# Hybrid decoder block on 8 cores: the mixer's program order, DRAM-cast attention weights, interleaved folds, and FFN tiles taken into attention's ring

### What does this kernel compute?

```python
for l in range(DEPTH):                          # DEPTH = 1
    h = rmsnorm(x, norm_mix_g[l])               # x (16, 2048, 1024)
    u = h @ w_in[l]                             # 1024 -> 1536
    u_conv, u_pool = u[..., :1024], u[..., 1024:]
    # A: GLU -> causal depthwise conv, width 31 -> layernorm over 512 channels -> silu
    y_conv = conformer_conv_mixer(u_conv, ...)
    # B: 4 groups of 128 channels, trailing mean over 2/4/8/16 positions minus self,
    #    per-group 128x128 linear map, per-channel scale
    y_pool = pooling_mixer(u_pool, pool_w[l], pool_scale[l])
    x = x + jnp.concatenate([y_conv, y_pool], -1) @ w_out[l]
    h = rmsnorm(x, norm_xattn_g[l]); mem_n = rmsnorm(mem, norm_mem_g[l])   # 256 memory tokens
    x = x + memory_cross_attention(h, mem_n, w_q[l], w_kv[l], w_o[l])      # 4 heads of 256
    h = rmsnorm(x, norm_ffn_g[l])
    # up 1024 -> 2*2816, causal depthwise conv width 3, silu(gate) * val, down 2816 -> 1024
    x = x + conv_ffn(h, w_up[l], ffn_dw_w[l], ffn_dw_b[l], w_down[l])
return rmsnorm(x, norm_final_g)
```

### What was edited?

The mixer's streams are reordered on all engines: the SiLU of block `it-2` goes between the tanh calls of iteration `it`, the transposes of the next block from the GLU part to the pool part of the projection, SyncE issues both layout changes at the start of an iteration, before the loads and stores of x. w_k, w_q, w_v and w_o are cast DRAM to DRAM in iterations 1 to 4 and loaded as bf16 by SyncE at the end. The last two output projections are put between the key projection and the folds. The second sequence's fold of w_o comes after the transposes of attention's first tiles. FFN's first four tiles are taken by attention's loop as tiles 32 to 35. At the start a narrow part of `vecs` is loaded first, and w_out and pool_w later. Some buffers move (VW, hT2, xb, the wup ring), so that their new neighbours in time don't overlap them.

```diff
@@ tensor: the mixer's input projection
-                    if b + 1 < NB:
-                        transposes("mix", (b + 1) * 4 + c)
                 for g in range(4):
...
                     mms(bk[:], [(w_in[:, 8 + g, k, :], h[:, k, :]) for k in range(KD)]).then_inc(*m_pool.ev((b, g)))
+                    if b + 1 < NB:
+                        transposes("mix", (b + 1) * 4 + g)
@@ tensor: order of the phases
-            for it in range(NB + 2):
-                if it < NB:
-                    stage1(it)
-                if it == NB:
-                    for i in range(4):
-                        transposes("mem", i)
-                if 1 <= it <= NB:
+            for it in range(NB):
+                stage1(it)
+                if it >= 1:
                     conv(it - 1)
-                if it == NB + 1:
-                    keys()
                 for g in range(8):
+                    if g == 7 and it >= 1:
+                        stat(it - 1)
                     if it >= 2:
                         wout(it - 2, g)
-                    if g == 4 and 1 <= it <= NB:
-                        stat(it - 1)
-                if 1 <= it <= NB:
+                if it >= 1:
                     poolproj(it - 1)
+            for i in range(4):
+                transposes("mem", i)
+            conv(NB - 1)
+            keys(NB - 1)
+            for g in range(8):
+                wout(NB - 2, g)
+            poolproj(NB - 1)
             fold_q()
+            for g in range(8):
+                wout(NB - 1, g)
             values()
-            fold_o()
+            fold_o(0)
             for i in range(4):
                 transposes("att", i)
+            fold_o(1)
             scores(0)
             for t in range(NTILE):
...
-                if t + 4 < NTILE:
-                    transposes("att", t + 4)
+                if t + 4 < NTILE + 4:
+                    transposes(*ahead(t + 4))
                 probs_t(t)
             att_out(NTILE - 1)
-            for i in range(4):
-                transposes("ffn", i)
@@ scalar
+            for it in range(NB):
                 for c in range(4):
+                    tanh(it, c)
+                    if it >= 2 and c in (1, 2):
+                        silu(it - 2, c - 1)
+                for g in range(4):
                     if it + 1 < NB:
-                        normed("mix", (it + 1) * 4 + c, xin[:, c, :])
-                    if it < NB:
-                        tanh(it, c)
-                for g in range(4):
-                    if it < NB:
-                        upool(it, g)
...
+                        normed("mix", (it + 1) * 4 + g, xin[:, g, :])
+                    upool(it, g)
...
                     pscale(it - 1)
-                    silu(it - 1)
@@ vector
-                        if g == 4:
-                            lnstat(it - 1, 0)
-                        if g == 5:
-                            lnstat(it - 1, 1)
-                        if g == 6:
-                            lnapply(it - 1, 0)
-                        if g == 7:
-                            lnapply(it - 1, 1)
...
+                if it >= 1:
+                    lnstat(it - 1, 1)
+                    lnapply(it - 1, 0)
+                    lnapply(it - 1, 1)
@@ gpsimd
-                    r0 = (it - 1) * 704
-                    e.dma_start(out=dwub[r0:r0 + 704], in_=dw_up[r0:r0 + 704]).then_inc(*d_wub.ev(it, 16))
-            e.wait_ge(*m_pool.at((NB - 1, 3)))
-            e.dma_start(out=wk[:], in_=dw_k).then_inc(*d_wk.ev(0, 16))
-            e.dma_start(out=wqt[:], in_=dw_qt).then_inc(*d_wqt.ev(0, 16))
-            e.wait_ge(*m_conv.at((NB - 1, 3)))
-            e.dma_start(out=wv[:], in_=dw_v).then_inc(*d_wv.ev(0, 16))
-            e.dma_start(out=wo[:], in_=dw_o).then_inc(*d_wo.ev(0, 16))
+                    src = (dw_k, dw_qt, dw_v, dw_o)[it - 1]
+                    e.dma_start(out=dwb[it - 1], in_=src).then_inc(*d_wb[it - 1].ev(0, 16))
+                elif it in (5, 6):
+                    cast_wup(it - 5)
             e.wait_ge(*m_vw.at((1, 7, 1)))
             e.dma_start(out=wdn[:], in_=dw_down).then_inc(*d_wdn.ev(0, 16))
+            e.wait_ge(*xo.at((6, 1)))
+            cast_wup(2)
+            e.wait_ge(*xo.at((14, 1)))
+            cast_wup(3)
@@ sync
-            e.dma_start(out=vecs[:], in_=dvec).then_inc(*d_vec.ev(0, 16))
+            load_mix(0, 0)
+            e.dma_start(out=vecs[:, 0:V_FW], in_=dvec[:, 0:V_FW]).then_inc(*d_gain.ev(0, 16))
...
+                if it >= 2:
+                    shuffle_y(it - 2)
+                if it < NB:
+                    shuffle_z(it)
+                if it == NB:
+                    e.wait_ge(*m_conv.at((NB - 1, 3)))
+                    e.wait_ge(*d_wb[2].at(0))
+                    e.dma_start(out=wv[:], in_=dwb[2]).then_inc(*d_wv.ev(0, 16))
+                    e.wait_ge(*d_wb[3].at(0))
+                    e.dma_start(out=wo[:], in_=dwb[3]).then_inc(*d_wo.ev(0, 16))
...
-                    e.wait_ge(*yln.at((it - 1, 3)))
-                    if it >= 2:
-                        e.wait_ge(*m_wout.at((it - 2, 7)))
-                    for p in range(4):
-                        for q in range(4):
-                            e.dma_start(out=yT[q * 32:(q + 1) * 32, 0:4, p * 128:(p + 1) * 128],
-                                        in_=ysl[p * 32:(p + 1) * 32, q * 4:(q + 1) * 4, :]).then_inc(*d_y.ev(it - 1, 16))
```

More of the change, by code:

```diff
@@ L83, in emit_program @@
     dwub = nc.dram_tensor("wub", [NFF * 128, 2 * D], BF16, kind="Internal").ap()
+    dwb = [nc.dram_tensor("wb%d" % i, [128, KD, D], BF16, kind="Internal").ap() for i in range(4)]
     dout = nc.dram_tensor("out", [NSEQ, SEQ, D], F32, kind="ExternalOutput").ap()
@@ L160, in emit_program @@
         VT = alloc([128, KD, BT], BF16, o)
-        o = [F0]
-        VW = alloc([128, 2, KD, D], BF16, o)
         o = [E0]
-        hT2 = alloc([128, 2, KD, BT], BF16, o)
-        xb = alloc([128, 8, D], F32, o)
         act0 = alloc([128, NFF, BT], BF16, o)
         aGV = [alloc([128, 2, BT], F32, o) for _ in range(2)]
+        hE = alloc([128, 2, 2, NFF, 2], F32, o)
+        hE1 = alloc([128, 2, NFF // 2], F32, o)
+        assert o[0] <= E0 + 32768
+        o = [E0 + 32768]
+        wup = [alloc([128, KD, 2, 128], BF16, o) for _ in range(4)]
+        act1 = alloc([128, NFF, BT], BF16, o)
+        aGV += [alloc([128, 2, BT], F32, o) for _ in range(2)]
         assert o[0] <= C0
@@ L173, in emit_program @@
         o = [F0]
[L174 to L177, removed]
+        xb = alloc([128, 8, D], F32, o)
         assert o[0] <= G0
         o = [G0]
-        wup = alloc([128, WRING, KD, 2, 128], BF16, o)
+        hT2 = alloc([128, 2, KD, BT], BF16, o)
         P = alloc([128, 2, 4, NMEM], BF16, o)
         PT = alloc([128, 2, KD, 128], BF16, o)
-        gfinb = alloc([128, D], F32, [G0 + 24576])
+        wup += [alloc([128, KD, 2, 128], BF16, o) for _ in range(2)]
+        gfinb = alloc([128, D], F32, [G0 + 16384])
         actT = [act0, act1]
@@ L192, in emit_program @@
         cst, cwd, cwv, dgx = sig("cst"), sig("cwd"), sig("cwv"), sig("dgx")
-        d_vec, d_pw, d_gf = sig("d_vec"), sig("d_pw"), sig("d_gf")
+        d_vec, d_gain, d_pw, d_gf = sig("d_vec"), sig("d_gain"), sig("d_pw"), sig("d_gf")
         d_win = [sig("d_win%d" % i) for i in range(6)]
         d_wout, d_wk, d_wqt, d_wv, d_wo, d_wdn = sig("d_wout"), sig("d_wk"), sig("d_wqt"), sig("d_wv"), sig("d_wo"), sig("d_wdn")
-        d_wub = sig("d_wub")
+        d_wub = [sig("d_wub%d" % i) for i in range(4)]
+        d_wb = [sig("d_wb%d" % i) for i in range(4)]
         d_xin = [sig("d_xin%d" % i) for i in range(4)]
@@ L351, in fold_o @@
                 e.wait_ge(*vted.at(7))
[L352 to L358, removed]
+                for kk in range(KD):
+                    h, kc = kk // 2, kk % 2
+                    for hf in range(2):
+                        bk = bank(("vw", s, kk, hf), vwed if hf else vwe, (s, kk))
+                        mms(bk[:], [(VT[:, 2 * h + cc, s * 256 + kc * 128:s * 256 + (kc + 1) * 128], wo[:, 2 * h + cc, hf * 512:(hf + 1) * 512])
+                                    for cc in range(2)]).then_inc(*m_vw.ev((s, kk, hf)))
             def scores(t):
@@ L393, in up @@
                     bk = bank(("up", b, j, xi), fc2, (b, j, xi))
-                    mms(bk[:], [(wup[:, n % WRING, k, xi, :], hT2[:, b % 2, k, :]) for k in range(KD)]).then_inc(*m_up.ev((b, j, xi)))
+                    mms(bk[:], [(wup[n % WRING][:, k, xi, :], hT2[:, b % 2, k, :]) for k in range(KD)]).then_inc(*m_up.ev((b, j, xi)))
             def down(b, g):
@@ L497, in pscale, with silu @@
                     e.activation(out=yT[:, 4 + g, :], in_=PB["pp", b, g][:], func=AF.Copy, scale=vcol(V_PSC + g)).then_inc(*psc.ev((b, g)))
-            def silu(b):
-                if b:
+            def silu(b, h):
+                if b and h == 0:
                     e.wait_ge(*d_y.at(b - 1))
-                for ct in range(16):
```

(186 more changed lines are left out.)

47 lines of the change are left out of this document (19 added, 28 removed).

### Where does the old version spend its time?

The page is one execution under the profiler, slowest core; times in us unless marked ns, Lnnn a source line. Parts: engine busy times, 40 slices in busy tenths (PEclk is TensorE's granted clock), DMA queues, the critical chain, the costliest instruction groups (busy, mean ns, idle before and its releaser), DMA issues.

```text
span 1900.1 us, 31309 instructions; the slowest of 8 cores (1888.4 to 1900.1 us)
## 1 busy us (share of the span) xinstructions
PE 1651.5 (87%) x9040; PEld 809.1 (43%) x9040; DVE 1226.7 (65%) x2373; ACT 874.9 (46%) x1727; POOL 520.4 (27%) x783
## 2 busy tenths in 40 slices
PE   0678878889628879999589999999999999999997
PEld 0344434544413345555244444444444444444443
DVE  4554566445614567777479776867778677777664
ACT  2434344343302556665366555545455454554440
POOL 5374335524300000000023333333322233233330
PEclk9888989999869989999889999999999999999998
DMA  9247888753773483332434344454454444444312
GB/s 179 87 108 132 147 143 187 166 152 110 137 159 127 135 198 134 134 136 109 178 131 167 128 133 166 142 178 145 133 189 135 164 149 155 162 135 143 134 67 89
DMA packets 102680, 271.04 MB, mean 143 GB/s; under 512 B 44144, under 2 KB 44272, under 8 KB 101104
## 3 DMA queue, kind: packets, MB, share of 16 engines
q1 hardware_dynamic: 99936, 237.97, 37.8%
q0 software_dynamic: 2576, 31.07, 11.3%
HBM read 241.34 MB, written 61.87 MB: 160 GB/s over the span
## 4 chain that ended last, share of the span: by engine, by line
PE 75%; DMA 7%; DVE 7%; SPq 4%; issue 3%; ACT 2%; DVEq 0%; POOLq 0%; ACTq 0%
PE pmb L259 71%; DMA x<-t 5%; SPq L1124 4%; PE ptb L267 2%; PE pmb L307 2%; DVE t L649 1%; DMA t<-vecs 1%; DVE t L651 1%; ACT t L505 1%; DVE t L704 1%; DVE t L730 1%; DVE t L653 1%; PE ptb L376 1%; DMA t<-x 1%; ACT t L470 1%
## 5 line engine op out<-in xcount | busy, mean ns | idle before, releaser
L259 PE MATMUL pmb<-t,t 128*128 128x512 bf16 x6816 | 1524.6, 385 | 82.7 <-DMA t<-t 52.1
L259 PEld LDWEIGHTS pmb<-t,t 128*128 128x128 bf16 x6816 | 670.1, 99 | 893.7 <-issue 135.9
L983 POOL TENSOR_TENSOR t<-t 128x512 bf16<-128x512 f32 x176 | 226.0, 1284 | 443.3 <-ACT t L543 406.6
L768 DVE SCALAR_TENSOR_TENSOR t<-pmb,t,t 128x511 f32<-128x511 f32 x352 | 262.1, 745 | 108.5 <-POOL t L975 81.8
L537 ACT ACTIVATE t<-pmb,t 128x512 f32<-128x512 f32 x352 | 275.6, 783 | 76.1 <-PE pmb L259 76.1
L771 DVE SCALAR_TENSOR_TENSOR t<-pmb,t,t 128x510 f32<-128x510 f32 x352 | 263.3, 748 | 38.6 <-DVE t L768 2.3
L730 DVE TENSOR_TENSOR t<-pmb,t 128x512 f32<-128x512 f32 x192 | 130.4, 687 | 155.8 <-PE pmb L259 155.7
L462 ACT ACTIVATE t<-t 128x1024 bf16<-128x1024 f32 x132 | 138.9, 1053 | 193.3 <-DVE t L730 150.6
L267 PE MATMUL ptb<-t,t 128*128 128x128 bf16 x800 | 69.6, 238 | 143.6 <-ACT t L470 134.7
L975 POOL TENSOR_TENSOR t<-t,t 128x2 f32<-128x2 f32 x264 | 59.4, 225 | 458.7 <-ACT t L537 422.5
L470 ACT ACTIVATE t<-t,t 128x1024 bf16<-128x1024 f32 x100 | 114.0, 1144 | 77.8 <-DVE t L653 77.0
(11 more groups left out here) (84 smaller groups left out, 968.0 us busy)
## 6 DMA issues: line engine op xcount, KB each, us to landing
t<-wub SPq DMA_DIRECT2D x176, 512.0 KB, 3.5
t<-x SPq DMA_DIRECT2D x160, 512.0 KB, 5.7
x<-t SPq DMA_DIRECT2D x64, 512.0 KB, 2.9
out<-t SPq DMA_DIRECT2D x32, 512.0 KB, 5.0
wub<-w_up POOLq DMA_DIRECT2D x4, 2816.0 KB, 32.6
t<-t SPq DMA_DIRECT2D x256, 32.0 KB, 2.4
t<-w_down POOLq DMA_DIRECT2D x1, 5632.0 KB, 40.8
t<-w_in POOLq DMA_DIRECT2D x6, 512.0 KB, 17.8
```

Source lines behind the costliest of these rows:

```text
L259: ins = e.matmul(out, lhsT=l, rhs=r, start=(i == 0), stop=(i == n - 1))
L768: e.scalar_tensor_tensor(out=a[:, 1:512], in0=bk[:, 0:511], scalar=vcol(V_FW + ch * 3 + 1), in1=a[:, 1:512], op0=ALU.mult, op1=ALU.add).th ...
L983: e.tensor_tensor(out=actT[b % 2][:, j, :], in0=aGV[n % NA][:, 0, :], in1=aGV[n % NA][:, 1, :], op=ALU.mult).then_inc(*fgt.ev((b, j)))
```

### What were the times without the change?

| | |
|---|---|
| median of 3 runs | 1905.64 us (1904.88 to 1980.96) |
| the profiled execution's own time | 1901.68 us |
| its span, slowest core | 1900.1 us (cores 1888.4 to 1900.1) |
| TensorE matmul busy | 1651.5 us (87%) |
| VectorE / ScalarE / GpSimd busy | 1226.7 / 874.9 / 520.4 us |

### What happened to the run time?

New time over old: 0.965, so faster.

| | before | after |
|---|---|---|
| undisturbed runs, us | 1904.0 to 1905.6 | 1837.4 to 1838.5 |
| ratio to before | 1 | 0.965 (95% interval 0.963 to 0.967) |
| span of core 6 | 1900.1 | 1839.2 |

The forecast was 1786 us (1755 to 1828), faster by 120 us; the kernel is faster by about 67 us. The profiled execution of the changed kernel had a lower clock on cores 0 to 3, so all rows of it are those of core 6, on the other die. In the kernel before, core 6 was the slowest core too.

What follows compares the result with a forecast made beforehand. TensorE was taken to bound the kernel, busy 1651 of 1900 us. Gains of 10 + 50 + 45 + 12 + 15 = 132 us, less 12 us given back, made 1786 us, between 1755 and 1828.

Steps and rivals of the forecast that it cites:

- the hole between mixer and attention: From 520 to 560 us TensorE works 3 us; earlier casts, key projection, output projection and w_q fold cover it: 45 us gained.
- attention's start: 17 us idle from 650 to 700 us, of which the second fold covers 12 us.
- 50 of 75 us of waits: Mixer: TensorE's waits for normalized tiles (47 us), output-projection banks (16) and layer-norm sums (12); 50 us of them go.
- 10 us at the start: Start: nothing is normalized until the wide vector load lands after 20.2 us; narrow part first, w_out later, gain 10 us.
- 12 us for SyncE's queue: Given back: served in order, a slow x1 store holds the next layout change, and the output projection waits; 12 us.
- Its way to a slower kernel: Every mixer iteration waits 20 us for stores, x loads behind layout changes, then VectorE: 160 us lost, 1934 us; chance 0.02.
- merging the FFN's first tiles into attention's loop: FFN entry: 12 us idle from 920 to 940 us at clock 0.84; the merged ring gives 15 us with the clock.

### Why was the prediction wrong?

The kernel before took 1905 us, the changed one 1838 us; the forecast was 1786 us. The direction was right, and the waits that it named did shrink. The sum was not right: two of its terms were given back, and both to the same cause, loads that land late when a cast-DMA runs beside them.

**The main cause of what was gained: the hand-over.** The prediction took 45 us for the hole between mixer and attention and 12 us for attention's start, 57 together. From the last convolution to the first exponential the kernel went from 172.5 to 119.9 us, 52.6 us less. This term was right within 5 us. With the weights of attention loaded and cast at the end as before, but the new order kept, this stretch took 148 to 153 us: on the core read here 149.6 us, so the early casts give 30 us and the order 23 us of it.

**The step that failed: the mixer.** The prediction took 50 of 75 us of waits away, plus 10 us at the start, and gave back 12 us for SyncE's queue: 48 us. Up to the last convolution the gain was 8.8 us on core 6, one of the cores that set the time; on core 5, one of the faster half, it was 34.5. The waits that it named shrank by more than it counted: up to that point on core 6, normalized tiles from 60.4 to 8.9 us, the adds of the output projection from 15.9 to 1.4, the layer-norm sums from 12.8 to 8.4. But 67.1 us of new waits came for ScalarE's scaling of the pool branch, in three stalls of 21 to 24 us. The missing step is this: ScalarE squares the next x tiles ahead of that scaling, in one stream, and in SyncE's stream the x loads had gone from ahead of the GLU's layout change to behind it, 10.3 us of issuing later, and so into the start of a weight cast. From 45 to 475 us ScalarE's waits for x loads rose from 22.1 to 115.1 us, and 38.9 us came for the memory tokens' tiles, which are behind the third stall. The prediction did name SyncE's queue as the danger, with 12 us for a layout change of y behind a slow store; TensorE waited only 6.9 us for layout changes there. Its way to a slower kernel did name x loads behind the layout changes, with 20 us in every iteration, through VectorE. The size was near, but it came in three iterations of eight, and through ScalarE.

What the runs show of this cause:
- With the x loads issued ahead of the GLU's layout change, those stalls were gone, and the last convolution started at 451 to 467 us on all cores instead of up to 501.
- With the casts taken out of iterations 1 to 4 and the loads left where they were, TensorE waited 1.1 us between 130 and 330 us on core 6, where the changed kernel waited 49.
- So neither the order nor the casts alone make the stall. An x load issued 0.4 us before a weight cast took 30.1 us. On core 5 the loads were issued 6.5 us earlier, the last of them 2.9 us before the cast, and held nobody up. Without a cast the same late loads took 7.0 us, with the stores of x1 right behind them in all three cases.
- With the loads issued by ScalarE, and so ahead of the cast again, the stalls were gone too, and the last convolution started at 461 to 468 us.

At the start the prediction counted 10 us for a narrow load of gains. The first projection began at 32.6 us instead of 48.9, but ScalarE's first tanh stands behind squares that waited for x loads until 55 us, and by the first convolution (109.4 us instead of 114.2) 5 us were left.

**The second step that failed: the entry to the FFN.** The prediction took 15 us for merging the FFN's first tiles into attention's loop. The idle time at the entry did go, from 14.1 us in its longest wait (before, from 600 to 1000 us) to 1.6, but attention and entry together went only from 277.0 to 276.1 us. The change also puts two casts of w_up into attention. The prediction gave them no price. They delay the loads of x1, and TensorE waited 18.0 us for the exponentials, two of three stalls beside these casts. Before it had no such wait. With these two casts left out, the stretch took 259 to 263 us and the kernel 1817.9 us: the 15 us were there, and the casts took them. The row of the longest wait at the entry before:

```profile
PE ptb L267 <- ACT t L470: 31.6, 7, 14.1
```

**Why repairing the mixer alone brings little.** With the loads put first the kernel took 1815 to 1836 us, with the loads issued by ScalarE 1836.0 us, although the late cores' mixer was over 30 us shorter. In the changed kernel cores 5 and 7 reach attention some 30 us ahead of cores 4 and 6, and the four need 275 to 281 us for it. With the mixer repaired all eight cores arrive within 22 us of each other, and attention takes 279 to 299 us; TensorE's waits for the exponentials on cores 4 to 7 go from 18 to 21 us up to 26 to 42. With the mixer repaired and the two casts left out attention takes 256 to 265 us, and the kernel 1801.8 to 1807.4 us, 0.946 of the time before where the changed kernel had 0.965. So the two failed terms explain 31 to 36 of the 52 us between forecast and result. Of the rest, a part is one more late layout change: in the profiled run of that kernel TensorE waited 39.1 us for it on the slowest core (1802.9 us; the next ended at 1796.2), behind a store of x1 that took 33.8 us, and one of its DMAs, issued 0.4 us behind a cast, took 26.3.

That cores which arrive together slow each other down through memory fits the numbers but was not isolated: no run here had one core alone. The Trainium skill, "HBM Reference", section "Specifications (TRN2)", states that the two cores of a pair share the bandwidth of their HBM domain. No run here shows that this is the cause.

What stays open: whether a cast alone, without the stores of x1, would hold an x load for 30 us, why only some of the loads right ahead of a cast are held, and why one of two neighbouring cores falls behind.

### What carries over to other kernels?

When a stream is reordered, follow each load to the first instruction that waits for it, and then to what stands behind that instruction in the same stream: here a late x load stopped TensorE through a scaling that doesn't read x. A cast-DMA moved off the critical path is not free where it lands; price it by the slowest load beside it, not by the mean DMA load, and look at which loads go out right ahead of it. And where the metric is the slowest core, look at all cores: cores 5 and 7 here ended at 1804 and 1812 us, cores 4 and 6 at 1831 and 1839.

### What did the runs show of the hardware?

- The mean DMA share of a stretch said little about a single load. On core 5 of the changed kernel the DMA engines were 0.96 busy from 166 to 176 us, and the four x loads of that time landed in 7.8 us at most; on core 6 they were 0.91 busy from 173 to 205 us, and one of the four took 30.1 us. Four loads of 512 KB with stores right behind them landed in 7.0 us (median) without a cast, and in 18.1 us (median, longest 30.1) with a cast that began 0.4 us after the last of them; the stores of x1 took 31.1 us there (median):

```profile
t<-x SPq DMA_DIRECT2D x4, 512.0 KB, 18.1
wb<-w_qt POOLq DMA_DIRECT2D x1, 2048.0 KB, 26.5
x<-t SPq DMA_DIRECT2D x4, 512.0 KB, 31.1
```

(DMA issues of core 6 of the changed kernel from 170 to 200 us: count, KB each, median us to landing.)

- A small DMA of 32 KB costs its issuer 0.64 us from one to the next (16 in 10.26 us): one layout change is the 10.3 us by which the x loads were later.
- In each of the three runs of the changed kernel in the table of results, one of two neighbouring cores (0 and 1, 2 and 3, 4 and 5, 6 and 7) ended 23 to 36 us before the other, in all four pairs, and which one it was changed from run to run. In the profiled run of the kernel before all cores ended within 12 us of each other.
